# First attention: probabilities copied by transfers and turned in float32r between weight products

## The chip, the cores and the metric

One core of a Trainium2 chip runs the whole kernel as one program. The metric is device time in microseconds (us), the median of several executions. The kernel is written engine by engine: TensorE (PE), VectorE (DVE), ScalarE (ACT), GpSimd (POOL) and SyncE (SP, which issues nearly all transfers) each run their own list of instructions in the order in which it is written, and wait for each other by semaphores.

## What is computed

Two blocks over 256 tokens of width 1024, all in float32: a first block (chunked band attention, MLP, a recurrent layer, MLP) and a second one (three mixers side by side). The change touches the attention of the first block only:

```python
def chunked_band_attention(h, w_qkv, w_o, rel_table):
    qkv = jnp.einsum('bsd,de->bse', h, w_qkv).reshape(B, S, 3, N_HEADS, HEAD_DIM)
    ...
        s = jnp.einsum('bqhd,bkhd->bhqk', q_c, k_band).astype(jnp.float32) * scale + bias
        s = jnp.where(key_pos[None, None, None, :] >= 0, s, NEG_INF)
        p = jax.nn.softmax(s, axis=-1).astype(v_band.dtype)
        return jnp.einsum('bhqk,bkhd->bqhd', p, v_band)
    ...
    return jnp.einsum('bsd,de->bse', o, w_o)
```

There are 16 heads of 64 columns. The kernel takes them as 8 pairs; for one head the scores are 256 queries by 256 keys, of which a 128x384 area is needed: 128x256 for the second half of the queries and 128x128 for the first.

## The kernel before

**Weights.** All weights pass in tiles of 1 MB through a ring of five buffers `raw`, in the order of `plan()`. ScalarE copies a half tile to `hi` as float32r (L852, the high part, rounded), VectorE subtracts it from `raw` and leaves the low part `lo` in the place of `raw` (L1379). A weight product is made of high times (x high, x low), 512 columns, L338, and low times x high, 256 columns, L346. A tile that yields features has two halves of 8 + 8 such products, `half(name, i, 0, ...)` into bank 0 and `half(name, i, 1, ...)` into bank 1. ScalarE copies the second 256 columns of a bank to `bt` (`second`, L883), and VectorE adds them to the first (`joined`). SP issues the load of tile u (`load`, L2073) when tile u - 5 has been used up (`tile_end`).

**The attention loop** (L568 to L587 on TensorE, L985 on ScalarE, L1500 on VectorE) has nine rounds, j = 0 to 8, one for each tile of `ATTN_TILES`: `wk` 1, `wq` 1, `wk` 2, `wq` 2, `wk` 3, `wq` 3, `wo` 0, 1, 2. Round j makes the first half of its tile, then the weighing of pair j - 2, the scores of pair j, the turn of the first head of pair j - 1, the second half of the tile, and the turn of the second head of pair j - 1. One pair goes this way:

- `pair_scores` (L548): both heads' scores, float32, to banks 4 and 6.
- VectorE (L1512) takes scores and bias to `L[e]`, e = 0 or 1 the head of the pair, with the row minimum of the negated sum. It waits there for the scores and for the turn that last read `L[e]` (`full["turn", i - 2]`). The list then goes on with `joined`, `o_low` (first head) or a low part of `mem` (second head), and the end of the softmax.
- ScalarE (L937, `soft`) makes the exponentials and their sums in place; VectorE (L1449, L1452) takes the reciprocal and scales, and counts `p_made`.
- `turn` (L494 to L499): three 128x128 blocks of `L[e]` are turned over by TensorE against `ident` in float32, into bank 5.
- ScalarE copies the bank to `PT[e]` (L942, `turned_pair`), after `second` and the copy of the last weighing (`oh`) in its round.
- `pair_av` (L559): `v` times `PT[0]` and `PT[1]` to bank 7; it waits for both copies. ScalarE copies bank 7 to `oh` (L993), VectorE takes the rest to `ol` (L1498) and frees the bank.

In each half round ScalarE first cuts half a tile that comes two tiles later (`at_half`, L852), VectorE half of the next tile (L1379). From round 4 on ScalarE also squares a part of `mem` at the end of its half round (L890, L894). Pair 7 is turned in round 8 and weighed behind the loop.

SP runs through the tiles (L2088): `load(u_)` and, behind the load of `wo` 0, that of `h` (1 MB, L2094). Nothing else is issued on its queue in these rounds.

Of the kernel before, what the change touches and what calls it, by code (L numbers as in the profile page):

```python
# [8 lines left out]
P = 128  # L9
# [3 lines left out]
F32 = mybir.dt.float32  # L13
F32R = mybir.dt.float32r
ALU = mybir.AluOpType
ACT = mybir.ActivationFunctionType
AX = mybir.AxisListType.X

RAW, HIS, BT = 5, 3, 3
# [71 lines left out]
def build(nc, A, out):  # L91
    ctx = ExitStack()

    def sem(name):
        return ctx.enter_context(nc.semaphore(name))
# [11 lines left out]
    toep_in, toep2_in, toep_cut = [sem(f"toep_in{i}") for i in range(4)], sem("toep2_in"), sem("toep_cut")  # L107
    first_in, warm_set, kq_scaled, q_scaled, mk_scaled, tok_made = (
        [sem(f"first_in{i}") for i in range(5)], sem("warm_set"), sem("kq_scaled"), sem("q_scaled"), sem("mk_scaled"), sem("tok_made"))
    eps_set, v_step, a_step = sem("eps_set"), sem("v_step"), sem("a_step")  # L110
    x_high, x_low = sem("x_high"), sem("x_low")
    sq_made, sq_added, rstd_made = sem("sq_made"), sem("sq_added"), sem("rstd_made")
# [40 lines left out]
    def slot(name, i, free=(NC, S), dt=F32, off=0):  # L153
        return place(name, o_slot[i] + off, free, dt)

    def small(name, free, dt=F32):
        n = 4
        for f in free:
            n *= f
        return place(name, region((n + 31) // 32 * 32), free, dt)  # L160

    vec = small("vec", [NV])
    ones = small("ones", [P])
    ident = small("ident", [P])
    gmask = small("gmask", [P])
    o_sq = region(4 * 1024)
    o_tmp = region(5 * 1024)
# [31 lines left out]
    q, k, v = slot("q", 5), slot("k", 6), slot("v", 7, [2, D])  # L199
    oh, ol = slot("oh", 10, dt=F32R), slot("ol", 11, dt=F32R)  # L200
    T = slot("T", 8, [16, 256])
    gw = slot("gw", 14, [2, NC, P])
    both = [place(f"both{i}", o_tmp + 2048 + 1536 * i, [384]) for i in range(2)]
    mk, mv = slot("mk", 3), slot("mv", 4, [2, D])
# [66 lines left out]
    def pe():  # L271
        PE = nc.tensor
# [266 lines left out]
        def pair_scores(j):  # L539

            p.wait_ge(kq_scaled, 4 * (j // 2) + 2 + j % 2)
            if j == 0:
                p.wait_ge(q_scaled, 1)
            done = [fill(("s", 2 * j + e), (4, 6)[e]) for e in range(2)]
            for a, b, n, c in ((P, S, S, 0), (0, P, P, 256)):
                for e in range(2):
                    r = slice(64 * e, 64 * e + 64)
                    m = PE.matmul(bank[(4, 6)[e]][:, c:c + n], q[r, j, a:b], k[r, j, 0:n], start=True, stop=True, skip_group_check=True)  # L548
                    if c:
                        m.then_inc(done[e], 1)  # L550
# [12 lines left out]
        def wo(i, cs=(0, 1)):  # L563
            for k_ in range(2):
                p.wait_ge(freed[7], free["av", 2 * i + k_][1])
                rows("wo", i, 4, oh[:, 2 * i:2 * i + 2, :], ol[:, 2 * i:2 * i + 2, :], cs, (k_,), 0 if len(cs) == 1 else 1)

        for j in range(9):  # L568
            name, i = ATTN_TILES[j]
            if name == "wo":  # L570
                wo(i, (1,))
            else:
                half(name, i, 0, X2, 0)
            if j >= 2:
                pair_av(j - 2)
            if j < 8:
                pair_scores(j)
            if j:
                turn(2 * j - 2, CAUSAL)
            if j == 8:  # L580
                turn(15, CAUSAL, 4)
            if name == "wo":
                wo(i, (0,))
            else:
                half(name, i, 1, X2, 1)
            if 0 < j < 8:
                turn(2 * j - 1, CAUSAL)  # L587
        pair_av(7)
        total("mem", 7)
        wo(3)  # L590
# [241 lines left out]
    def act():  # L832
# [25 lines left out]
        def at_half(name, i, j):  # L858
            hi_to(2 * (T_OF[name, i] + HIS - 1) + j + 1)
# [117 lines left out]
        for j in range(2):  # L977
            second("wq", j, scale=0.125)

        def turned_pair(n):  # L980
            if n >= 2:
                a.wait_ge(*full["av", n // 2 - 1])
            turned(n, 384)

        for j in range(9):  # L985
            name, t = ATTN_TILES[j]
            for e in range(2):
                at_half(name, t, e)
                if name != "wo":
                    second(name, 2 * t + e, scale=0.125 if name == "wq" else 1.0)  # L990
                if e == 0 and j >= 2:
                    a.wait_ge(*full["av", j - 2])
                    ACTE.activation(oh[:, j - 2, :], bank[7][:, 0:S], ACT.Copy).then_inc(o_high, 1)  # L993
                if e == 0 and j:
                    turned_pair(2 * j - 2)
                if e and j:
                    turned_pair(2 * j - 1)
                if j < 8:
                    n = 2 * j + e
                    a.wait_ge(*free["s", n])  # L1000
                    soft(n, TT)
                if 4 <= j < 8:
                    square("mem", [mem[:, n, :] for n in range(NC)], 2 * (j - 4) + e)
# [358 lines left out]
    def dve():  # L1362
# [137 lines left out]
        for j in range(9):  # L1500
            name, t = ATTN_TILES[j]
            for e in range(2):
                at_half(name, t, e)
                if j < 8:
                    i = 2 * j + e
                    Lb, s_ = L[e], stat[:, i % 16, :]
                    d.wait_ge(*full["s", i])
                    d.wait_ge(toep_cut, i // 4 + 1)
                    if j:
                        d.wait_ge(*full["turn", i - 2])  # L1510
                    for m, (c, f, b0) in enumerate([(0, 256, 0), (256, 384, 128)]):
                        x = DVE.tensor_tensor_reduce(out=Lb[:, c:f], in0=bank_of["s", i][:, c:f], in1=T[:, i, b0:256], scale=-1.0,  # L1512
                                                     scalar=3.4e38, op0=ALU.add, op1=ALU.min, accum_out=s_[:, m:m + 1])
                    x.then_inc(free["s", i][0], 1)
                if name == "wk":
                    joined(k[:, 2 * t + e, :], "wk", 2 * t + e)
                if name == "wq":
                    joined(q[:, 2 * t + e, :], "wq", 2 * t + e, scale=0.125)
                if e == 0 and j >= 2:
                    o_low(j - 2)  # L1520
                if e == 1 and j < 8:
                    split_low("mem", mem[:, j, :], mh, ml, "g_mem_2", j)
                if j < 8:
                    soft(i, TT)
# [540 lines left out]
    def sp():  # L2065
        SP = nc.sync
        s = Side(SP)

        def load(u_):
            name, i = PLAN[u_]  # L2070
            if u_ >= RAW:
                s.wait_ge(*tile_end[u_ - RAW])
            SP.dma_start(raw[u_ % RAW][:, :], A[name][i]).then_inc(raw_in[u_ % RAW], 16)  # L2073

        SP.dma_start(first[:, :], A["first"][:, 0:3 * S + 16]).then_inc(first_in[0], 16)
        SP.dma_start(second_[:, :], A["second"]).then_inc(first_in[1], 16)
        for k_ in range(3):
            SP.dma_start(front[k_][:, :], A["front"][:, k_, :]).then_inc(first_in[k_ + 2], 16)
        SP.dma_start(hx[:, 4:NC, :], A["xT"]).then_inc(x_in, 16)
        SP.dma_start(vec[:, :], A["vec"]).then_inc(vec_in, 16)  # L2080
        load(2)
        SP.dma_start(ones[:, :], A["ones"]).then_inc(ones_in, 16)
        SP.dma_start(ident[:, :], A["ident"]).then_inc(ident_in, 16)
        SP.dma_start(gmask[:, :], A["gmask"]).then_inc(gmask_in, 16)
        load(3)
        load(4)
        SP.dma_start(mem[:, :, :], A["memT"]).then_inc(mem_in, 16)
        for u_ in range(5, TILES):  # L2088
            load(u_)
            if 5 <= u_ < 9:  # L2090
                i = u_ - 5
                SP.dma_start(T[:, 4 * i:4 * i + 4, :], A["T"][:, 4 * i:4 * i + 4, :]).then_inc(toep_in[i], 16)
            if u_ == T_OF["wo", 0]:
                SP.dma_start(h[:, :, :], A["x"].rearrange("(s p) d -> p s d", p=P)).then_inc(h_in, 16)  # L2094
            if u_ == T_OF["w1_0", 8]:
                SP.dma_start(bo[:, :], bass.AP(A["bo"].tensor, 0, [[0, P], [1, D]])).then_inc(bo_in, 16)
            if u_ == T_OF["w1_1", 8]:
                SP.dma_start(gF[:, :], bass.AP(A["gF"].tensor, 0, [[0, P], [1, D]])).then_inc(gf_in, 16)
            if u_ == T_OF["wf", 0]:
                s.wait_ge(ox_gated, 4)  # L2100
                SP.dma_start(gP[:, :], bass.AP(A["gP"].tensor, 0, [[0, P], [1, D]])).then_inc(gp_in, 16)
        for n in range(4):
            s_, r = half_of(n // 2, n % 2)
            s.wait_ge(res_made, n + 1)
            SP.dma_start(out[s_ * P:(s_ + 1) * P, r], res[:, s_, r]).then_inc(out_done, 16)
        s.wait_ge(out_done, 4 * 16)
# [93 lines left out]
```

## Time and profile before

| | us |
|---|---|
| median of 3 runs (lowest, highest) | 976.76 (976.54, 977.17) |
| the profiled execution | 976.28 |
| its span, first to last instruction | 975.0 |
| TensorE busy | 968.3 |
| VectorE busy | 680.5 |
| ScalarE busy | 589.0 |
| nine rounds of the attention loop | about 40 to 110 us of the span |

Busy times count an instruction from start to end; on TensorE neighbours overlap, so the distance from one start to the next is the price of an instruction there, and its duration is longer. An idle time stands in brackets behind an instruction, with the engine or transfer that ended it.

### The profile page before, as it was taken

Reading aid. Unit: us, or ns where it says so; the run is one execution under the profiler, and the core shown is the slowest. Engines: PE = TensorE matmul, PEld = TensorE weight load, DVE = VectorE, ACT = ScalarE, POOL = GpSimd, SP = SyncE. Lnnn points to the kernel's source line nnn. Section 1 sums busy time; section 2 is a strip of 40 time slices with the busy share of each in tenths; the row PEclk is TensorE's granted clock in tenths of the full one; section 3 lists DMA queues with packets and bytes.
Section 4 is the critical chain, followed back from the end, with each engine's and each line's share of the span. In section 5 each row is a group of like instructions: output and inputs, shape, how many; then the busy total and the mean of one; then the engine's idle time right before and its main releaser. Section 6 shows DMA issues by size and latency. Waiting matters only on the chain.

```text
span 975.0 us, 13399 instructions
## 1 busy us (share of the span) xinstructions
PE 968.3 (99%) x5146; PEld 826.5 (85%) x5146; DVE 680.5 (70%) x1161; ACT 589.0 (60%) x1042; POOL 66.1 (7%) x80
## 2 busy tenths in 40 slices
PE   9999999999999999999999999999999999999997
PEld 6887788888888898888888888888888888988886
DVE  5887776665667789666665688778767554877564
ACT  6777755454456897645454466547876555684443
POOL 1323110000000242000000000000011000000000
PEclk9999999999999999999999999999999999999999
DMA  9753545655455445545555556455553544335551
GB/s 367 301 197 132 181 173 189 222 178 210 173 203 183 148 159 196 182 184 189 222 178 211 173 204 245 171 175 193 194 169 103 195 146 169 133 130 210 175 191 44
DMA packets 27119, 180.33 MB, mean 185 GB/s; under 512 B 2992, under 2 KB 3888, under 8 KB 6320
## 3 DMA queue, kind: packets, MB, share of 16 engines
q1 hardware_dynamic: 26336, 176.98, 50.8%
q0 software_dynamic: 288, 2.10, 0.6%
q8 instruction: 41, 0.67, 0.3%
q10 hardware_dynamic: 432, 0.39, 0.1%
q14 instruction: 22, 0.18, 0.0%
HBM read 178.41 MB, written 1.05 MB: 184 GB/s over the span
## 4 chain that ended last, share of the span: by engine, by line
PE 99%; DMA 1%; DVE 0%; ACT 0%; SPq 0%; issue 0%; DVEq 0%
PE bank L293 16%; PE bank L295 16%; PE bank L294 16%; PE bank L338 14%; PE bank L366 11%; PE bank L346 7%; PE bank L372 6%; PE bank L308 1%; PE bank L498 1%; PE bank L514 1%; PE bank L619 1%; PE bank L548 1%; PE bank L309 1%; PE bank L559 1%; DMA front<-in_front 1%; PE bank L434 0%
## 5 line engine op out<-in xcount | busy, mean ns | idle before, releaser
L1379 DVE TENSOR_TENSOR lo<-raw,hi 128x1024 fp32r<-128x1024 f32 x318 | 376.0, 1230 | 20.1 <-ACT hi L852 19.9
L852 ACT ACTIVATE hi<-raw 128x1024 fp32r<-128x1024 f32 x318 | 320.2, 1050 | 100.1 <-PE bank L295 98.2
L338 PE MATMUL bank<-X,hi 128*128 128x512 f32 x536 | 141.8, 397 | 0.0
L883 ACT ACTIVATE bt<-bank 128x256 f32<-128x256 f32 x135 | 51.2, 382 | 140.6 <-PE bank L372 66.3
L366 PE MATMUL bank<-X,hi 128*128 128x512 f32 x480 | 118.8, 390 | 0.0
L338 PEld LDWEIGHTS bank<-X,hi 128*128 128x128 f32 x536 | 96.7, 189 | 16.9
L366 PEld LDWEIGHTS bank<-X,hi 128*128 128x128 f32 x480 | 90.2, 188 | 17.6
L1393 DVE TENSOR_TENSOR zr<-bank,bt 128x256 f32<-128x256 f32 x64 | 27.2, 424 | 108.4 <-ACT bt L883 108.4
L293 PE MATMUL bank<-hi,zh 128*128 128x512 f32 x256 | 100.0, 390 | 0.0
L295 PE MATMUL bank<-hi,zl 128*128 128x512 f32 x256 | 99.8, 390 | 0.0
L294 PE MATMUL bank<-lo,zh 128*128 128x512 f32 x256 | 99.6, 389 | 0.0
L346 PEld LDWEIGHTS bank<-X,lo 128*128 128x128 f32 x536 | 73.1, 190 | 5.4
L346 PE MATMUL bank<-X,lo 128*128 128x256 f32 x536 | 74.7, 282 | 0.0
L293 PE MATMUL bank<-hi,X 128*128 128x512 f32 (+1 forms) x176 | 67.9, 386 | 0.0
L295 PE MATMUL bank<-hi,X 128*128 128x512 f32 (+1 forms) x176 | 66.9, 380 | 0.0
L294 PE MATMUL bank<-lo,X 128*128 128x512 f32 (+1 forms) x176 | 66.8, 380 | 0.0
L372 PEld LDWEIGHTS bank<-X,lo 128*128 128x128 f32 x480 | 61.5, 191 | 2.3
L372 PE MATMUL bank<-X,lo 128*128 128x256 f32 x480 | 62.3, 283 | 0.0
L295 PEld LDWEIGHTS bank<-hi,zl 128*128 128x128 f32 x256 | 48.1, 188 | 10.4
L294 PEld LDWEIGHTS bank<-lo,zh 128*128 128x128 f32 x256 | 48.1, 188 | 10.2
L293 PEld LDWEIGHTS bank<-hi,zh 128*128 128x128 f32 x256 | 48.2, 188 | 8.9
L1027 ACT ACTIVATE zh<-zf 128x256 fp32r<-128x256 f32 x64 | 26.6, 415 | 21.3 <-DVE zf L1550 21.3
(349 smaller groups left out, 1546.5 us busy)
## 6 DMA issues: line engine op xcount, KB each, us to landing
raw<-in_w SPq DMA_DIRECT2D x64, 1024.0 KB, 4.7
raw<-in_rin SPq DMA_DIRECT2D x8, 1024.0 KB, 4.7
raw<-in_wk SPq DMA_DIRECT2D x4, 1024.0 KB, 10.3
raw<-in_wq SPq DMA_DIRECT2D x4, 1024.0 KB, 8.3
raw<-in_wo SPq DMA_DIRECT2D x4, 1024.0 KB, 4.9
raw<-in_mk SPq DMA_DIRECT2D x4, 1024.0 KB, 4.7
raw<-in_mv SPq DMA_DIRECT2D x4, 1024.0 KB, 4.7
raw<-in_rout SPq DMA_DIRECT2D x4, 1024.0 KB, 4.7
```

The source lines that it names most:

```text
L293: PE.matmul(o, ah, bh, start=start, stop=False)
L294: PE.matmul(o, ah, bl, start=False, stop=False)
L295: return PE.matmul(o, al, bh, start=False, stop=stop)
L338: return PE.matmul(bank[b][:, :], wh[:, c:c + P], x[:, k_, :, :].rearrange("p a b -> p (a b)"), start=k_ == 0, stop=k_ == NC - 1, skip_gro ...
L346: PE.matmul(bank[b][:, 0:S], wl[:, c:c + P], x[:, k_, 0, :], start=False, stop=False, skip_group_check=True)
L366: return PE.matmul(bank[banks[j]][:, :], wh[:, c:c + P], x[:, k_, :, :].rearrange("p a b -> p (a b)"), start=k_ == 0, stop=j == 1 and k_ = ...
L372: return PE.matmul(bank[banks[j]][:, 0:S], wl[:, c:c + P], x[:, k_, 0, :], start=False, stop=j == 0 and k_ == NC - 1, skip_group_check=True)
L852: ACTE.activation(hi[u_ % HIS][:, c], raw[u_ % RAW][:, c], ACT.Copy).then_inc(hi_cut, 1)
L883: ACTE.activation(bt[n % BT][:, :], bank_of[key][:, S:2 * S], func, scale=scale, **kw).then_inc(bt_made, 1)
L1027: ACTE.activation(zh[i % 3][:, j, :], zf[c % 4][:, :], ACT.Copy).then_inc(z_high, 1)
L1379: DVE.tensor_tensor(lo[u_ % RAW][:, c], raw[u_ % RAW][:, c], hi[u_ % HIS][:, c].bitcast(F32), ALU.subtract).then_inc(lo_cut, 1)
L1393: DVE.tensor_tensor(dst, first, rest, ALU.add).then_inc(free[key][0], 1)
```

## The change

Seven pairs (0 to 6) no longer have their probabilities turned from `L[e]` in float32. SP copies `L[e]` to `Lt[e]`, a float32r tensor in a slot that is free then, by one transfer for each head (`move_pair`, 192 KB each). TensorE turns from there in float32r, against a float32r copy of `ident` that ScalarE makes once (`turner`), and these turns stand between weight products: the first head's at the end of the round behind its scores' round, into bank 5, the second head's between the fifth and the sixth product of the next round's first half, into bank 7. The scores now come before the weighing in a round. ScalarE makes both copies to `PT` in the first half of the round that weighs the pair, before `second`. VectorE waits for the copy to `Lt[e]` (`p_moved`) where it waited for a turn. SP places the two copies of pair j ahead of the load that follows the first load issued in round j + 1. Pair 7 is turned as before.

```diff
--- before.py
+++ after.py
@@ -107,6 +107,8 @@
     toep_in, toep2_in, toep_cut = [sem(f"toep_in{i}") for i in range(4)], sem("toep2_in"), sem("toep_cut")
     first_in, warm_set, kq_scaled, q_scaled, mk_scaled, tok_made = (
         [sem(f"first_in{i}") for i in range(5)], sem("warm_set"), sem("kq_scaled"), sem("q_scaled"), sem("mk_scaled"), sem("tok_made"))
+    turner_made = sem("turner_made")
+    p_moved = [sem(f"p_moved{e}") for e in range(2)]
     eps_set, v_step, a_step = sem("eps_set"), sem("v_step"), sem("a_step")
     x_high, x_low = sem("x_high"), sem("x_low")
     sq_made, sq_added, rstd_made = sem("sq_made"), sem("sq_added"), sem("rstd_made")
@@ -162,6 +164,7 @@
     vec = small("vec", [NV])
     ones = small("ones", [P])
     ident = small("ident", [P])
+    turner = small("turner", [P], F32R)
     gmask = small("gmask", [P])
     o_sq = region(4 * 1024)
     o_tmp = region(5 * 1024)
@@ -199,6 +202,7 @@
     q, k, v = slot("q", 5), slot("k", 6), slot("v", 7, [2, D])
     oh, ol = slot("oh", 10, dt=F32R), slot("ol", 11, dt=F32R)
     T = slot("T", 8, [16, 256])
+    Lt = [slot(f"Lt{e}", 4, [384], F32R, off=1536 * e) for e in range(2)]
     gw = slot("gw", 14, [2, NC, P])
     both = [place(f"both{i}", o_tmp + 2048 + 1536 * i, [384]) for i in range(2)]
     mk, mv = slot("mk", 3), slot("mv", 4, [2, D])
@@ -565,26 +569,42 @@
                 p.wait_ge(freed[7], free["av", 2 * i + k_][1])
                 rows("wo", i, 4, oh[:, 2 * i:2 * i + 2, :], ol[:, 2 * i:2 * i + 2, :], cs, (k_,), 0 if len(cs) == 1 else 1)
 
+        def turn_moved(j, e):
+
+            n = 2 * j + e
+            p.wait_ge(p_moved[e], 16 * (j + 1))
+            done = fill(("turn", n), (5, 7)[e])
+            for src, dst in CAUSAL:
+                m = PE.transpose(bank[(5, 7)[e]][:, dst:dst + P].bitcast(F32R), Lt[e][:, src:src + P], turner[:, :])
+            m.then_inc(done, 1)
+
+        p.wait_ge(turner_made, 1)
         for j in range(9):
             name, i = ATTN_TILES[j]
             if name == "wo":
-                wo(i, (1,))
+                for c in (0, 1):
+                    p.wait_ge(freed[7], free["av", 2 * i + c][1])
+                    rows("wo", i, 4, oh[:, 2 * i:2 * i + 2, :], ol[:, 2 * i:2 * i + 2, :], (1,), (c,), 0)
+                    if c == 0:
+                        turn_moved(j - 2, 1)
             else:
-                half(name, i, 0, X2, 0)
+                half(name, i, 0, X2, 0, range(0, 5))
+                if j >= 2:
+                    turn_moved(j - 2, 1)
+                half(name, i, 0, X2, 0, range(5, 8))
+            if j < 8:
+                pair_scores(j)
             if j >= 2:
                 pair_av(j - 2)
-            if j < 8:
-                pair_scores(j)
-            if j:
-                turn(2 * j - 2, CAUSAL)
             if j == 8:
+                turn(14, CAUSAL)
                 turn(15, CAUSAL, 4)
             if name == "wo":
                 wo(i, (0,))
             else:
                 half(name, i, 1, X2, 1)
             if 0 < j < 8:
-                turn(2 * j - 1, CAUSAL)
+                turn_moved(j - 1, 0)
         pair_av(7)
         total("mem", 7)
         wo(3)
@@ -977,6 +997,9 @@
         for j in range(2):
             second("wq", j, scale=0.125)
 
+        a.wait_ge(ident_in, 16)
+        ACTE.activation(turner[:, :], ident[:, :], ACT.Copy).then_inc(turner_made, 1)
+
         def turned_pair(n):
             if n >= 2:
                 a.wait_ge(*full["av", n // 2 - 1])
@@ -986,15 +1009,16 @@
             name, t = ATTN_TILES[j]
             for e in range(2):
                 at_half(name, t, e)
+                if e == 0 and j >= 2:
+                    turned_pair(2 * j - 4)
+                    turned_pair(2 * j - 3)
                 if name != "wo":
                     second(name, 2 * t + e, scale=0.125 if name == "wq" else 1.0)
                 if e == 0 and j >= 2:
                     a.wait_ge(*full["av", j - 2])
                     ACTE.activation(oh[:, j - 2, :], bank[7][:, 0:S], ACT.Copy).then_inc(o_high, 1)
-                if e == 0 and j:
-                    turned_pair(2 * j - 2)
-                if e and j:
-                    turned_pair(2 * j - 1)
+                if j == 8:
+                    turned_pair(14 + e)
                 if j < 8:
                     n = 2 * j + e
                     a.wait_ge(*free["s", n])
@@ -1507,7 +1531,7 @@
                     d.wait_ge(*full["s", i])
                     d.wait_ge(toep_cut, i // 4 + 1)
                     if j:
-                        d.wait_ge(*full["turn", i - 2])
+                        d.wait_ge(p_moved[e], 16 * j)
                     for m, (c, f, b0) in enumerate([(0, 256, 0), (256, 384, 128)]):
                         x = DVE.tensor_tensor_reduce(out=Lb[:, c:f], in0=bank_of["s", i][:, c:f], in1=T[:, i, b0:256], scale=-1.0,
                                                      scalar=3.4e38, op0=ALU.add, op1=ALU.min, accum_out=s_[:, m:m + 1])
@@ -2085,7 +2109,19 @@
         load(3)
         load(4)
         SP.dma_start(mem[:, :, :], A["memT"]).then_inc(mem_in, 16)
+        def move_pair(j):
+
+            for e in range(2):
+                if j:
+                    s.wait_ge(*full["turn", 2 * j - 2 + e])
+                s.wait_ge(p_made, 2 * j + e + 1)
+                SP.dma_start(Lt[e][:, :].bitcast(F32), L[e][:, 0:384]).then_inc(p_moved[e], 16)
+
         for u_ in range(5, TILES):
+            for j in range(7):
+                name, i = ATTN_TILES[j + 1]
+                if u_ == T_OF[name, i] + RAW:
+                    move_pair(j)
             load(u_)
             if 5 <= u_ < 9:
                 i = u_ - 5
```

## Rows read from the trace of the kernel before

**Rows 1.** The page: the span, and the chain that ended last by engine.
```profile
span 975.0 us, 13399 instructions
...
PE 99%; DMA 1%; DVE 0%; ACT 0%; SPq 0%; issue 0%; DVEq 0%
```

**Rows 2.** TensorE in order of time, round 2: start us, us, engine, line, operation, count.
```profile
53.57 1.87 PE L338 MATMUL bank<-X,hi 128*128 128x512 f32 x7
...
56.56 0.87 PE L559 MATMUL bank<-PT,v 128*64 128x256 f32 x8
57.36 0.92 PE L548 MATMUL bank<-k,q 64*128 64x256 f32 x8
58.22 0.55 PE L498 MATMUL bank<-ident,L 128*128 128x128 f32 x3
58.52 1.86 PE L338 MATMUL bank<-X,hi 128*128 128x512 f32 x7
...
61.41 0.49 PE L498 MATMUL bank<-ident,L 128*128 128x128 f32 x3
61.65 1.87 PE L338 MATMUL bank<-X,hi 128*128 128x512 f32 x7
```

**Rows 3.** The same view: round 0, and float32 turns in a row later.
```profile
39.75 1.77 PE L338 MATMUL bank<-X,hi 128*128 128x512 f32 x7
41.36 1.11 PE L346 MATMUL bank<-X,lo 128*128 128x256 f32 x8
42.31 0.39 PE L338 MATMUL bank<-X,hi 128*128 128x512 f32 x1
42.63 0.92 PE L548 MATMUL bank<-k,q 64*128 64x256 f32 x8
...
119.09 1.91 PE L514 MATMUL bank<-ident,h 128*128 128x128 f32 x16
```

**Rows 4.** VectorE in order of time: the first head's scores in rounds 2, 3, 4, 6.
```profile
58.94 0.42 DVE L1512 CUSTOM_DVE_ANT_0 L<-bank,T 128x256 f32<-128x256 f32 x1 [0.93 <-PE bank L498]
...
67.00 0.42 DVE L1512 CUSTOM_DVE_ANT_0 L<-bank,T 128x256 f32<-128x256 f32 x1 [0.98 <-PE bank L498]
...
75.12 0.42 DVE L1512 CUSTOM_DVE_ANT_0 L<-bank,T 128x256 f32<-128x256 f32 x1 [0.93 <-PE bank L498]
...
91.27 0.41 DVE L1512 CUSTOM_DVE_ANT_0 L<-bank,T 128x256 f32<-128x256 f32 x1
```

**Rows 5.** ScalarE in order of time: before round 0, then behind the cuts of tiles.
```profile
39.95 0.39 ACT L883 ACTIVATE bt<-bank 128x256 f32<-128x256 f32 x1 [1.76 <-PE bank L338]
40.23 1.05 ACT L852 ACTIVATE hi<-raw 128x1024 fp32r<-128x1024 f32 x1
...
64.96 0.36 ACT L883 ACTIVATE bt<-bank 128x256 f32<-128x256 f32 x1
...
81.44 0.36 ACT L883 ACTIVATE bt<-bank 128x256 f32<-128x256 f32 x1
...
98.06 0.36 ACT L993 ACTIVATE oh<-bank 128x256 fp32r<-128x256 f32 x1
...
106.47 0.49 ACT L942 ACTIVATE PT<-bank 128x384 f32<-128x384 f32 x1
106.86 1.05 ACT L852 ACTIVATE hi<-raw 128x1024 fp32r<-128x1024 f32 x1
```

**Rows 6.** SP's issues in order of time, round 2.
```profile
53.51 0.33 SPq L2073 DMA_DIRECT2D raw<-in_wo  x1
53.88 0.44 SPq L2094 DMA_DIRECT2D h<-in_x  x1
```

**Rows 7.** Transfers issued: count, KB each, us from issue to landing (these two; last stores).
```profile
raw<-in_wo SPq DMA_DIRECT2D x1, 1024.0 KB, 4.8
h<-in_x SPq DMA_DIRECT2D x1, 1024.0 KB, 6.9
...
out<-res SPq DMA_DIRECT2D x4, 256.0 KB, 2.0
```

## The prediction

> **What bounds the kernel now.** I read the profile's page first: TensorE is 99% of the chain that ended last [rows 1], and the 99% is spread over all weight products. So a microsecond that TensorE gains or loses inside the first attention should reach the end almost whole, unless a later stage takes it up; nothing in the page points to one. Then I read the stretch that the change touches, TensorE in order of time, one round of the loop over `ATTN_TILES` [rows 2], then its start [rows 3]. A round (j = 2 here) lasts 61.65 - 53.57 = 8.08 us: first half of a weight tile 2.99, `pair_av` 0.80, `pair_scores` 0.86, first turn 0.30, second half 2.89, second turn 0.24. TensorE waits for nobody in it. The partners come next. VectorE subtracts the scores into `L[0]` (L1512) 58.94 - 53.57 = 5.37 us after the round's start, and at 67.00 it had idled 0.98 us for the turn that frees `L[0]` [rows 4]: there is under 1 us of slack in its own loop. ScalarE makes the softmax's exponentials and then its cut of the next tile, and is free again at 64.96 [rows 5]. Last, SP's issues: the load of a tile leaves at 53.51, that is 0.06 us before the round begins, because it waits for the end of the tile before [rows 6].
>
> Below, S is the start of a round, and the gate is how long after S VectorE may overwrite `L[0]`.
>
> **The change part by part.**
>
> *Turns.* 14 turns of three 128x128 blocks leave the float32 blocks and go between weight products in float32r. In the trace a turn costs 0.30 us behind the scores and 0.24 us behind a weight product, and the first weight product that follows float32 work is late: a first half takes 2.99 us, while 8 products of 0.227 and 8 of 0.119 (1.61 us for seven, 0.95 us for eight, [rows 3]) make 2.77; some 0.10 of the rest is the step from product to scores (0.32 instead of 0.227, [rows 3]), 0.12 the step back. A round loses 0.30 + 0.24 + 0.12 = 0.66 us and gains two turns in float32r. No row shows one. From below three blocks cost half a 256-column product each, 3 x 0.06 = 0.18 us; from above 3 x 0.109 = 0.33 us, the pitch of the 16 float32 transposes in a row [rows 3] (1.91 us less the 0.27 of one, over 15). I take 0.24, today's price next to a product. The gain is 7 x (0.66 - 0.48) = 1.26 us, between 0 and 2.1. The Trainium skill's TensorE: Matmul & The Clock Gate, section Back-to-back issue gap, gives about 81 ns for a 128-column product with its weight load; three make an estimate of 0.243 us, with which the gain would be 1.2 us; no run here shows it in float32r.
>
> *The turner.* ScalarE copies `ident` to `turner` behind the second `wq` 0 copy, and TensorE waits for it ahead of round 0. That copy cannot begin before the product it reads has ended: it starts at 39.95, ScalarE's next instruction at 40.23 [rows 5]. With the turner there and 0.39 us long, TensorE goes on at 40.62 instead of 39.75 [rows 3]: 0.87 us, once, with everything else on TensorE queued behind it. Bounds 0.6 (a copy of half the columns and no handover) to 1.0.
>
> *The wait on `L`.* VectorE now waits for the copy of `L[0]` to `Lt[0]`, 192 KB, and behind VectorE's wait stand its lows of the next tile and the second head's softmax. SP issues the copy right behind the load of a tile, at S + 0.3. The load lands 4.8 us after its issue [rows 7]. How long a copy needs behind it I take from `h`, 1 MB issued 0.37 us after a load [rows 6] and landed 6.9 us after its issue [rows 7]: 53.88 + 6.9 = 60.78 against 53.51 + 4.8 = 58.31, so 2.47 us per MB and 0.46 us for 192 KB. The gate is -0.06 + 4.8 + 0.46 + 0.05 (an estimate for the handover) = 5.25 us, about today's 5.37. In round 2 the copy stands behind `h` as well: 60.78 + 0.46 - 53.57 = 7.67, with handover 7.7. For the copy itself there are bounds only, as no row shows a transfer inside SBUF: from below the same copy not queued, 2.0 us like a store of 256 KB [rows 7]; from above those 2.0 us spent behind the load's landing, a gate near 7.2. I take the value behind `h`, the nearest row of the same queue. SP's own waits (`p_made`, the turn before) end before the next tile does, so the loads behind them are not late.
>
> *The weighing of the pair (`pair_av`), which comes first.* Today ScalarE's copies to `PT` lie half a round or more ahead of it. In the new order both copies of a pair are made in the first half of the round that uses them, behind ScalarE's cut of the tile. From VectorE's 58.94 [rows 4] to the end of that cut 64.96 [rows 5] are 6.02 us; two copies need 0.39 + 0.49 (106.47 and 106.86, [rows 5]) and a handover of some 0.1: 7.0 us from the gate of one round until TensorE may weigh in the next. TensorE comes to it at S + 3.97: half 2.99 - 0.12, turn 0.24, scores 0.86. A round without a wait is 8.08 - 0.18 = 7.9 us. So the wait is
>
> gate + 7.0 - (length of the round before) - 3.97,
>
> and as a wait lengthens its own round, it spares the next one: two neighbours add up to gate - 4.87. Neither TensorE's order nor anything else covers this; TensorE's second half and all later work queue behind it.
>
> - Rounds 2 and 3 together: 7.7 - 4.87 = 2.8 us (round 1 is shorter by a turn, so both do wait).
> - Round 4: 5.25 + 7.0 - 9.2 - 3.97 is below zero.
> - Round 5: from round 4 on ScalarE squares `mem` before its cut, 75.12 to 81.44 [rows 4, 5] is 6.32 and the chain 7.25 or so: 0.6 us; round 6 nothing.
> - Round 7: 91.27 to 98.06 is 6.79 [rows 4, 5], chain 7.7: 5.25 + 7.7 - 7.9 - 3.97 = 1.1 us.
> - Round 8 has no scores, so TensorE arrives at 3.1: 5.25 + 7.7 - 9.0 - 3.1 = 0.85 us.
>
> That is 5.4 us. With a gate 0.3 lower to 0.5 higher it is 4.5 to 6.9.
>
> *The second bank* takes the second head's turn from bank 5 to bank 7, where the weighing's result lies; `o_low` has freed it a round earlier. Nothing. The head's first five products before the turn ask for the second low cut 0.4 us or more earlier than today; that wait (VectorE's 58.94 + 3.6) lies inside the wait for `PT` and costs nothing as long as the latter is there.
>
> **Sum.** +5.4 (waits for `PT`) + 0.87 (turner) - 1.26 (turns) = +5.0 us. The profiled execution took 976.28 us (span 975.0); it becomes 981.3. The median of the runs shown is 976.76, 0.48 above it, so I forecast 981.8. This case's own range is 4.5 + 0.6 - 2.1 = +3.0 to 6.9 + 1.0 - 0 = +7.9: 979.8 to 984.7.
>
> **Rivals.**
>
> *The copies do not queue behind the load.* Then they land 0.37 + 2.0 us after the load's issue, and the gate is the scores themselves, S + 4.1, under the 4.87 from which the waits begin. What is left is round 8's, 4.1 + 7.7 - 7.9 - 3.1 = 0.8 us: +0.8 + 0.87 - 1.26 = +0.4, 977.2, not slower in a way that can be measured. For it speaks only that no row shows a transfer inside SBUF, whose data need not come from where the load's do; against it, that `h` landed 2.47 us after the load in front of it, as one queue would. The Trainium skill's DMA: Bandwidth & Descriptors, section Queues, rings and completion order, says that on each DMA engine descriptors are taken in ring order, and that SP owns one row of rings; by that rule this rival falls and the sum stays at +5.0, and `h` agrees with its 2.47 us. 0.15.
>
> *Faster.* The same, with float32r turns at their lower bound and the turner hidden: -2.1 us, 974.7. It decides only where all three hold. 0.04.
>
> *The copy inside SBUF is slow.* With the upper bound of the gate, 7.2, rounds 2 and 3 wait 4.8 us, rounds 4 to 6 about 1.2 each, 7 and 8 about 2 each: 12.4 us, so +12, 988.8. For it speaks only that the row is missing. 0.16.
>
> **How the numbers follow.** The main case has 0.65 and gives 981.8. About 2 us (0.2%) is what a measurement of this kernel can tell from no change. Main case and slow copies lie above that: slower 0.81; the first rival and little else is within: same 0.15; faster 0.04. The range reaches from the first rival's 977 to 986.5, part of the way into the slow copies, and leaves out about 0.18.
>
> **What would show it.** In the profile of the changed kernel TensorE's idle time before the weighing (L559 today) should be named with ScalarE's `PT` as releaser, 5 to 6 us in total, most of it in rounds 2, 3, 7 and 8; a wait of 0.9 us for the turner ahead of round 0; VectorE should wait for a DMA into `Lt` where it waited for a turn; the copy should land about 5 us after its issue, and 7 in round 2; three float32r blocks should take 0.2 to 0.3 us, with no gap to the product behind them. I am wrong if the copies land within 3 us of their issue, if `PT` is ready when TensorE comes, or if turns in float32r are dearer than in float32.

## The result and the profile after

The kernel with the change takes 984.31 us (median of 6 runs, 983.57 to 984.50), the kernel before beside it 976.65 (6 runs, 976.32 to 977.17): 1.0078 times as long, with an interval of 1.0068 to 1.0089, or +7.66 us. 981.8 was forecast, in a range of 977.0 to 986.5. The profiled execution took 984.23 us.

Its page, the span and the chain that ended last by engine, answers to [rows 1]:

```profile
span 982.9 us, 13427 instructions
...
PE 93%; DMA 3%; ACT 2%; DVE 2%; issue 1%; SPq 0%; DVEq 0%
```

TensorE's share of the chain fell from 99% to 93%, and transfers, ScalarE and VectorE stand in the chain now. The waits view of the kernel after, 40 to 122 us (who waits, for what; sum in us, times, longest), says where:

```profile
DVE L L1536 <- DMA Lt<-L: 8.1, 6, 2.3
...
PE bank L563 <- ACT PT L962: 4.3, 5, 1.2
...
PE bank L350 <- DVE lo L1403: 1.5, 2, 0.9
...
PE bank L342 <- ACT turner L1001: 0.9, 1, 0.9
```

TensorE in order of time in the kernel after, for [rows 2, 3] (L563 is the weighing, L552 the scores, L578 a moved turn, L350 a low product):

```profile
39.76 0.39 PE L342 MATMUL bank<-X,hi 128*128 128x512 f32 x1
41.02 1.17 PE L342 MATMUL bank<-X,hi 128*128 128x512 f32 x4 [0.87 <-ACT turner L1001]
...
57.42 0.38 PE L350 MATMUL bank<-X,lo 128*128 128x256 f32 x1 [0.94 <-DVE lo L1403]
...
60.78 0.87 PE L563 MATMUL bank<-PT,v 128*64 128x256 f32 x8 [0.56 <-ACT PT L962]
...
66.94 0.39 PE L350 MATMUL bank<-X,lo 128*128 128x256 f32 x1 [0.60 <-DVE lo L1403]
...
70.30 0.87 PE L563 MATMUL bank<-PT,v 128*64 128x256 f32 x8 [0.55 <-ACT PT L962]
...
74.00 0.36 PE L578 MATMUL bank<-turner,Lt 128*128 128x128 f32 x3
74.20 1.17 PE L342 MATMUL bank<-X,hi 128*128 128x512 f32 x4
75.21 0.75 PE L350 MATMUL bank<-X,lo 128*128 128x256 f32 x5
...
78.30 0.87 PE L563 MATMUL bank<-PT,v 128*64 128x256 f32 x8
...
87.37 0.87 PE L563 MATMUL bank<-PT,v 128*64 128x256 f32 x8 [0.87 <-ACT PT L962]
...
104.80 0.87 PE L563 MATMUL bank<-PT,v 128*64 128x256 f32 x8 [1.16 <-ACT PT L962]
...
113.10 0.87 PE L563 MATMUL bank<-PT,v 128*64 128x256 f32 x8 [1.15 <-ACT PT L962]
```

The rounds, from the first product of one to the first product of the next, read from the same view of both kernels (us):

| round | 0 | 1 | 2 | 3 | 4 | 5 | 6 | 7 | 8 | to the next stage |
|---|---|---|---|---|---|---|---|---|---|---|
| before | 6.64 | 7.18 | 8.08 | 8.09 | 8.09 | 8.08 | 7.98 | 8.12 | 7.49 | 76.57 |
| after | 6.71 | 7.09 | 9.88 | 9.50 | 8.01 | 9.07 | 7.94 | 9.45 | 8.79 | 83.26 |
| difference | +0.07 | -0.09 | +1.80 | +1.41 | -0.08 | +0.99 | -0.04 | +1.33 | +1.30 | +6.69 |

The last column runs from round 0's first product to the first one of the `mem` weights behind the loop, and is called the loop below. The step from the last product ahead of round 0 to the first of round 0 grew by 1.03 us (39.76 to 41.02, 1.26 where products stand 0.23 apart). These two make 7.72 us, and the kernel is 7.66 slower. From the first `mem` product to the end of the span both kernels take the same, 858.7 us before and 858.6 after (975.0 - 116.32 and 982.9 - 124.28): nothing behind the loop gives any of it back or adds to it.

One link of the chain, from the chain of waits of the kernel after, 40 to 127 us (start, us, what), rounds 4 and 5; pieces under 0.23 us are left out:

```profile
74.19 0.33 SPq L2097
74.61 5.29 DMA Lt<-L
80.07 0.43 DVE L L1536
80.78 0.38 issue
81.16 0.58 ACT L L957 x3
82.00 0.23 issue
82.23 0.28 DVE L L1476
82.52 1.13 DVE lo L1403
83.65 0.34 DVE L L1536
84.24 0.35 ACT L L957
84.65 0.57 ACT L L957 x3
85.22 0.31 ACT sq L914
85.53 0.95 ACT hi L872
86.48 0.76 ACT PT L962 x2
87.37 0.87 PE bank L563 x8
```

This is the path of the forecast with every station on it: the copy leaves behind a load, VectorE may overwrite `L[0]` when it has landed, then comes VectorE's list with the softmax, ScalarE's cut, the two copies to `PT`, and the weighing of the next round. The chain goes this way three times, from the copies at 56.32, 74.61 and 91.69. The copy at 48.30 stands ahead of the first of them: it holds up VectorE's scores, and the softmax behind these releases the copy at 56.32.

The issues of the kernel after, us from issue to landing, for [rows 7]: the load and the first head's copy of round 4, `h` and the first head's copy of round 2, and the second head's copy of round 3, which was issued at 69.31, shortly before the load in front of it landed (64.69 + 5.3 = 69.99):

```profile
raw<-in_wo SPq DMA_DIRECT2D x1, 1024.0 KB, 5.2
Lt<-L SPq DMA_DIRECT2D x1, 192.0 KB, 5.3
...
h<-in_x SPq DMA_DIRECT2D x1, 1024.0 KB, 7.7
Lt<-L SPq DMA_DIRECT2D x1, 192.0 KB, 6.8
...
Lt<-L SPq DMA_DIRECT2D x1, 192.0 KB, 2.1
```

The same transfer takes 2.1 us when the load in front of it has nearly landed and 5.3 right behind a load: it is not slow, it queues.

### The profile page after: what moved, and what is told of

It is laid out like the page before. It is cut to its first block, busy times and chain, and to the rows that moved or that the text cites. A ratio compares the mean times of both kernels' runs of the same rounds, so it can differ in the third digit from the quotient of the medians.

```text
span 982.9 us, 13427 instructions
## 1 busy us (share of the span) xinstructions
PE 968.6 (99%) x5146; PEld 826.2 (84%) x5146; DVE 680.5 (69%) x1161; ACT 588.0 (60%) x1043; POOL 66.2 (7%) x80
## 4 chain that ended last, share of the span: by engine, by line
PE 93%; DMA 3%; ACT 2%; DVE 2%; issue 1%; SPq 0%; DVEq 0%
PE bank L297 16%; PE bank L299 16%; PE bank L298 15%; PE bank L342 13%; PE bank L370 11%; PE bank L350 6%; PE bank L376 6%; DMA Lt<-L 2%; PE bank L312 1%; PE bank L518 1%; PE bank L639 1%; ACT L L957 1%; PE bank L313 1%; DMA front<-in_front 1%; PE bank L502 1%
## 5 line engine op out<-in xcount | busy, mean ns | idle before, releaser
L350 PEld LDWEIGHTS bank<-X,lo 128*128 128x128 f32 x536 | 74.0, 190 | 8.0 <-DVE lo L1403 1.9
L350 PE MATMUL bank<-X,lo 128*128 128x256 f32 x536 | 76.2, 282 | 1.5 <-DVE lo L1403 1.5
L957 ACT ACTIVATE L<-L,stat 128x256 f32<-128x256 f32 (+1 forms) x56 | 25.5, 456 | 27.7 <-DVE stat L1536 17.0
```

Source lines behind the costliest of these rows:

```text
L350: PE.matmul(bank[b][:, 0:S], wl[:, c:c + P], x[:, k_, 0, :], start=False, stop=False, skip_group_check=True)
L957: i = ACTE.activation(Lb[:, c:e], Lb[:, c:e], ACT.Exp, scale=-1.0, bias=s_[:, m:m + 1], accum_out=s_[:, 2 + m:3 + m])
```

## The experiments

The theory is that of the prediction: a copy queued behind a load sets when VectorE may go on, and five stations later (softmax, low cut, second softmax, ScalarE's cut, copies to `PT`) that sets when TensorE may weigh. The rivals are that the copies are slow by themselves, that ScalarE's order or `h` is the cause, and that the turns are dear. "Loop" is the time defined above; the last column is the median less that of the kernel before, run beside it.

| kernel | edit | median us (lowest to highest, runs) | ratio, interval | loop | against before |
|---|---|---|---|---|---|
| before | | 976.65 | 1 | 76.57 | |
| after | | 984.31 (983.57 to 984.50, 6) | 1.0078, 1.0068 to 1.0089 | 83.26 | +7.66 |
| e1 | turner made earlier | 983.71 (983.32 to 983.79, 4) | 1.0071, 1.0056 to 1.0086 | 83.31 | +7.25 |
| e2 | first copy ahead of the load | 979.67 (978.99 to 980.23, 6) | 1.0031, 1.0019 to 1.0043 | 78.13 | +3.21 |
| e3 | `h` two tiles earlier | 983.87 (983.16 to 984.13, 4) | 1.0074, 1.0057 to 1.0091 | 82.01 | +7.41 |
| e4 | `PT` ahead of the cut | 981.71 (981.45 to 982.57, 4) | 1.0053, 1.0038 to 1.0068 | 80.35 | +5.25 |
| e7 | e1 and e2 | 978.01 (977.49 to 978.71, 10) | 1.0016, 1.0007 to 1.0026 | 78.22 | +1.66 |
| e9 | e7, turns in float32 | 978.40 (977.01 to 978.84, 10) | 1.0018, 1.0009 to 1.0028 | 78.58 | +2.05 |
| e6 | e7, no transfers | 977.54 (977.42 to 978.35, 10) | 1.0013, 1.0004 to 1.0023 | 77.75 | +1.19 |
| e8 | e7, `PT` first, turns together | 976.85 (976.00 to 977.68, 11) | 1.0004, 0.9995 to 1.0012 | 77.33 | +0.50 |
| e11 | e8, `h` earlier | 976.24 (975.57 to 978.42, 11) | 0.9999, 0.9990 to 1.0008 | 76.56 | -0.09 |

**e2, the first head's copy ahead of the load of its round.** It takes the queueing of that copy away. The load now leaves half a microsecond behind the copy (in round 4 the copy at 71.20, the load at 71.72); the second head's copy still goes behind the load.

```diff
-                if u_ == T_OF[name, i] + RAW:
-                    move_pair(j)
+                if u_ == T_OF[name, i] + RAW:
+                    move(j, 1)
+                if u_ == T_OF[name, i] + RAW - 1:
+                    move(j, 0)
```

> The changed kernel with SP's order turned: the first head's copy of a pair is issued ahead of the load of the same round instead of behind it (and so ahead of h in round 2); the second head's copy stays. My theory: the gate falls from 5.8 us (8.5 in round 2) to about 4.1 us behind the round's start, where the scores are ready; that is below 4.9, so the waits for PT vanish in rounds 2 to 6 and under 1 us each is left in rounds 7 and 8: 984.3 - 5 to 6 = 978.3 to 979.3 us. Rival 'the turns themselves, the split half and the extra transfers cost the time': no more than 1 us is saved, 983.3 to 984.3. Rival 'ScalarE's order alone makes PT late': the waits for PT stay, 983.5 to 984.3.

The loop falls by 5.13 us, the median by 4.6. Waits of e2, 38 to 125 us:

```profile
PE bank L563 <- ACT PT L962: 1.8, 3, 1.1
...
PE bank L342 <- ACT turner L1001: 0.9, 1, 0.9
DVE L L1536 <- DMA Lt<-L: 0.7, 1, 0.7
```

VectorE's waits for a copy shrink from six (8.1 us) to one (0.7), the low products wait no more, and five waits for `PT` become three, the longest of them round 8's. The transfers of e2 in round 3, the load and the first head's copy, us from issue to landing:

```profile
raw<-in_wo SPq DMA_DIRECT2D x1, 1024.0 KB, 5.0
Lt<-L SPq DMA_DIRECT2D x1, 192.0 KB, 2.1
```

In all seven rounds that copy lands 2.1 to 2.2 us after its issue now. So the place in the queue is the cause of most of the loss, and a copy inside SBUF is not slow. The median lies 0.4 us over the expectation: a wait of 0.25 us in round 3 was left that was not expected, and round 8's, 1.14, is over the 1 us allowed for it (round 7's is 0.39). Copies issued on another engine's queue were not tried.

**e3, `h` two tiles earlier,** so that round 2's copies stand behind one transfer less.

```diff
-            if u_ == T_OF["wo", 0]:
+            if u_ == T_OF["wo", 0] - 2:
                 SP.dma_start(h[:, :, :], ...
```

> The changed kernel with h loaded two tiles earlier, before the first copy is issued, so that round 2's copy stands behind one load only. My theory: the gate of round 2 falls from 8.5 to 5.8 us; the waits of rounds 2 and 3 (3.1 us together) fall to what round 1's gate leaves, about 1.8; round 4, which had no wait, gets some of it back (up to 0.9) and round 5 loses as much: -1.0 to -1.5, 982.8 to 983.3 us. A rival that takes the waits to be a fixed price of each round: 984.3.

The loop falls by 1.25 us, as expected; the medians cannot tell the two kernels apart (the intervals overlap), and e3's lies 0.6 over the expectation. Waits of e3, 38 to 125 us:

```profile
DVE L L1536 <- DMA Lt<-L: 7.0, 6, 2.1
...
PE bank L563 <- ACT PT L962: 4.3, 6, 1.5
...
PE bank L350 <- DVE lo L1403: 0.9, 1, 0.9
```

The sum for `PT` is the same 4.3 us with one wait more: round 3 has none now, rounds 4, 5, 6, 7 and 8 have 0.57, 0.29, 0.45, 0.90 and 1.50 where rounds 5, 7 and 8 had them. A wait in one round spares the next, as the prediction's formula says, so that taking one away shifts those behind it. A fixed price of each round would not do that.

**e4, ScalarE's copies to `PT` ahead of its cut,** which takes one station out of the chain.

```diff
             for e in range(2):
-                at_half(name, t, e)
                 if e == 0 and j >= 2:
                     turned_pair(2 * j - 4)
                     turned_pair(2 * j - 3)
+                at_half(name, t, e)
```

> The changed kernel with ScalarE's two copies to PT ahead of its cut of the next tile in the round, not behind it. My theory: the chain from the gate to the weighing shrinks by the cut, 0.95 us (7.0 to 6.05); the pairs of rounds lose about that each, and rounds 2 and 3 keep the wait of round 2's late gate: waits of 3.5 to 4.3 instead of 6.5 us, 981.5 to 982.5. Rival 'only the transfers matter' (the queue as such): 984.3. If ScalarE's order were all of it: 978 or below.

The loop falls by 2.91 us, and the median lies within the expectation. Waits of e4, 38 to 125 us:

```profile
PE bank L350 <- DVE lo L1403: 1.9, 2, 1.0
...
PE bank L563 <- ACT PT L962: 1.1, 2, 0.9
PE bank L342 <- ACT turner L1001: 0.9, 1, 0.9
DVE L L1536 <- DMA Lt<-L: 6.7, 4, 2.1
```

The wait for `PT` goes from 4.3 to 1.1. Rounds 2 and 3 no longer wait for it; what is left there is the wait for VectorE's low cut, 0.94 and 0.95 us (0.94 and 0.60 in the kernel after), which the new order of ScalarE's work does not remove. VectorE still waits 6.7 us for the copies, so e4 cures one consequence and e2 the cause.

**e1, the copy to `turner` made behind `inverse_root("mix0")`,** earlier in ScalarE's list, and **e7, e1 and e2 together** (the same edit on e2).

```diff
         inverse_root("mix0")
+        a.wait_ge(ident_in, 16)
+        ACTE.activation(turner[:, :], ident[:, :], ACT.Copy).then_inc(turner_made, 1)
...
-        a.wait_ge(ident_in, 16)
-        ACTE.activation(turner[:, :], ident[:, :], ACT.Copy).then_inc(turner_made, 1)
```

> The changed kernel with one edit: ScalarE copies ident to turner some 10 us earlier, ahead of the high parts of mem, so that TensorE finds it ready. My theory (7.7 us of loss = a wait for the turner of 0.9 to 1.0 us, waits of the weighing for PT and of the low products of about 6.5 us that begin at the gate, less a gain of about 0.5 us): TensorE goes from the wq 0 product to round 0 without a gap, 983.3 us (-1.0), waits in rounds 2, 3, 5, 7, 8 unchanged. Rival 'the loss is in the turns themselves': the same, as the turner's wait is seen in the trace either way. A rival that the wait is taken up later: 984.3, no change.

> Both edits that worked by the trace in one kernel: the first head's copy ahead of the load, and the turner made early. My theory: the two add up, as the turner's wait lies ahead of the loop and the gate in it: 979.7 - 1.0 = 978.6 us, with waits for PT left in rounds 7 and 8 (about 1.5 us) and 0.2 in round 3. Rival 'what TensorE gains ahead of the loop it waits for in the loop': 979.7.

In both the wait ahead of round 0 is gone from the trace and the loop is as long as without the edit (83.31 against 83.26, 78.22 against 78.13). By medians the edit gives 0.4 us in e1 and 1.55 between e2 and e7 (each against the kernel before on its own chip), so the medians alone do not settle whether it gives the 1.0 expected. The profiled executions of the kernel after and of e1 differ by 0.5 us in when TensorE's first `sq,ones` product starts (28.4 and 28.9); from that product to the end e1 is 0.9 us shorter, and e7 is 1.0 shorter than e2. That agrees with the named wait of 0.87 and the 1.03 from start to start. The median of e7 lies 0.6 us under its expectation.

**e9, e7 with the moved turns in float32** at the same places, against `ident`.

```diff
-                m = PE.transpose(bank[(5, 7)[e]][:, dst:dst + P].bitcast(F32R), Lt[e][:, src:src + P], turner[:, :])
+                m = PE.transpose(bank[(5, 7)[e]][:, dst:dst + P], Lt[e][:, src:src + P].bitcast(F32), ident[:, :])
```

> The price of float32r in a turn by itself: the kernel with the first head's copy ahead of the load and the early turner, but with the 14 moved turns made in float32 (the same Lt read as float32, against ident) at the same places between weight products. By the changed kernel's trace a turn in float32r costs 0.20 us and makes the next product 0.10 late; by the trace of before one in float32 costs 0.24 and 0.12. My theory: 14 x 0.06 = 0.8 us more where TensorE does not wait, and so 0.6 to 0.8 us above its neighbour, 979.2 to 979.4. Rival 'float32 work between float32r products costs a change of mode of its own': 2 us or more above.

TensorE in e9, the second head's turn of round 5 and the products behind it:

```profile
80.10 0.49 PE L578 MATMUL bank<-ident,Lt 128*128 128x128 f32 x3
80.34 0.71 PE L342 MATMUL bank<-X,hi 128*128 128x512 f32 x2
80.89 0.52 PE L350 MATMUL bank<-X,lo 128*128 128x256 f32 x3
```

The same in e7:

```profile
80.18 0.37 PE L578 MATMUL bank<-turner,Lt 128*128 128x128 f32 x3
80.38 0.70 PE L342 MATMUL bank<-X,hi 128*128 128x512 f32 x2
80.92 0.52 PE L350 MATMUL bank<-X,lo 128*128 128x256 f32 x3
```

A turn costs 0.24 us in float32 and 0.20 in float32r, and the two products behind it take 0.55 and 0.54, where two of 0.227 make 0.455: the late product follows a turn of either type. What makes it late was not tried. A round without a wait lasts 8.12 to 8.14 us in e9 and 8.02 in e7. In float32r all seven rounds' turns are worth 0.4 us of the loop here, as longer rounds spare some of the waits. The medians lie 0.4 apart in overlapping ranges, less than the 0.6 to 0.8 expected, and the 2 us or more of the rival did not come.

**e6, e7 without transfers:** VectorE writes the scaled probabilities itself, in float32r, to two pairs of `Lt`.

```diff
-                i = DVE.tensor_scalar(Lb[:, c:e], Lb[:, c:e], s_[:, 4 + m:5 + m], None, ALU.mult)
+                dst = Lb[:, c:e] if to is None else to[:, c:e]
+                i = DVE.tensor_scalar(dst, Lb[:, c:e], s_[:, 4 + m:5 + m], None, ALU.mult)
...
-                        d.wait_ge(p_moved[e], 16 * j)
+                        d.wait_ge(p_made, i - 1)
```

> No transfers at all: VectorE writes the scaled probabilities straight to Lt in float32r (rounded, which changes the result's precision), two sets of Lt, and L is free as soon as it has been scaled; early turner; turns, splits and ScalarE's order as in the changed kernel. My theory: the gate is the scores (S + 4.1), as with the copy ahead of the load: waits only in rounds 7 and 8, 978.0 to 978.6 us. Rival 'the turns themselves and the split halves cost the time': 983.

The loop is 0.47 us shorter than e7's and the median half a microsecond under the expectation, with waits of 0.40 and 1.12 us for `PT` left in rounds 7 and 8. So well-placed transfers cost half a microsecond of the loop in all; the 1.52 us of waits left cover the 1.18 us by which its loop is still longer than that of the kernel before (77.75 against 76.57).

**e8, e7 with `PT` first and both turns at the end of a round,** six blocks in a row with one late product, the first half unsplit, and **e11, e8 with `h` two tiles earlier.**

```diff
-                half(name, i, 0, X2, 0, range(0, 5))
-                if j >= 2:
-                    turn_moved(j - 2, 1)
-                half(name, i, 0, X2, 0, range(5, 8))
+                half(name, i, 0, X2, 0)
...
                 turn_moved(j - 1, 0)
+                turn_moved(j - 1, 1)
```

> The version that I expect to be the best: first head's copy ahead of the load, early turner, ScalarE's copies to PT ahead of its cut, and both turns of a pair one behind the other at the end of a round, so that the first half of a tile is no longer split. My theory: no wait is left but some 0.3 us in round 8; the second turn no longer makes a product late, so a round loses 0.5 us to turns where the kernel before loses 0.66: 7 x 0.16 = 1.1 us less than the kernel before, and 0.3 us of waits: 975.5 to 976.2 us, within 0.2% of the kernel before. Rival 'the second turn of a pair now comes too early for its copy': waits for a transfer on TensorE, 978 or more.

> The version with both turns at the end of a round, copy ahead of the load, early turner and copies to PT first, and now h loaded two tiles earlier, so that the second head's copy of round 2 no longer stands behind h. Its trace without this edit showed one wait of TensorE for that copy, 1.06 us, and one of 0.46 us for PT in round 8. My theory: the first goes and nothing takes its place, 976.85 - 1.1 = 975.7 us, 0.6 to 0.7 us below the kernel before, which is less than can be told from no change. Rival 'rounds 3 and 4 take the time back': 976.5 to 976.9.

TensorE in e8, the turns of rounds 2 and 3:

```profile
61.98 0.45 PE L578 MATMUL bank<-turner,Lt 128*128 128x128 f32 x3 [1.06 <-DMA Lt<-L]
...
69.78 0.62 PE L578 MATMUL bank<-turner,Lt 128*128 128x128 f32 x6
```

In round 2 the second head's copy stands behind `h`, and now TensorE waits for it directly, 1.06 us; its median lies 0.65 us above the upper end of the expectation. With `h` earlier (e11) that wait is gone, one of 0.20 us comes in round 3, and the loop falls by 0.77 to 76.56, the 76.57 of the kernel before. Its median is 976.24 against 976.33 for the kernel before beside it, 0.5 us over the expectation. With every wait but 0.7 us taken away (0.20 and round 8's 0.46), the change gives back what it costs and no more that can be measured: no version here beats the kernel before.

## Why the prediction came out as it did

The mechanism came as forecast: the copy lands behind the load, VectorE goes on late, and five rounds wait for `PT`. Three terms of the sum were mis-sized: the gate and with it the waits, the turns, and the turner.

**What bounds the kernel** held: what TensorE lost in the loop and ahead of it (7.72 us) reached the end whole.

**The turner** held with its place, its cause and the named wait (0.87); from start to start it is 1.03 us, 0.16 over the forecast and just over its upper bound of 1.0. The copy took 0.30 us instead of 0.39, and 0.25 us passed from its end at 40.77 to TensorE's product at 41.02, where the sum had no handover.

**The turns** missed, and the failing step is "0.12 the step back", put down to float32 work and so dropped for the new turns. A float32r turn has a late product behind it too: from 74.20 four products take 1.01 us, where four of 0.227 make 0.91. So two moved turns cost 2 x (0.20 + 0.10) = 0.60 us, not 0.48, against 0.66 before: the rounds that wait for nobody, 4 and 6, gain 0.08 and 0.04 instead of 0.18. Over the loop the waits below add 7.11 and the loop grew by 6.69, so the turns gave 0.42 us, which is 7 x (0.66 - 0.60), instead of 1.26. Three blocks took 0.20, less than the 0.24 taken: 67 ns for a block between products. The Trainium skill's TensorE: Matmul & The Clock Gate, section Back-to-back issue gap, gives about 81 ns for a 128-column product with its weight load, from which the prediction estimated 0.243 us; here the trace's 67 ns decides.

**The wait on `L`** held as a mechanism: VectorE's wait is named with the copies. The gate was taken too low: VectorE went on 6.06 us after S in round 1 and 5.73 to 5.88 in rounds 3 to 7 instead of 5.25, and 8.48 instead of 7.7 in round 2. The copy's own price behind a load was right: at 74.61 + 5.3 = 79.91 it lands 0.52 behind the load's 74.19 + 5.2 = 79.39 (forecast 0.46), and 0.44 behind `h` in round 2 (56.32 + 6.8 = 63.12 against 54.98 + 7.7 = 62.68). What failed is the term "4.8": a load with a copy queued behind it lands after 5.1 to 5.3 us, and `h` after 7.7 instead of 6.9. The handover, 0.16 us from 79.91 to VectorE's 80.07, was taken as 0.05. The copy did not always leave at S + 0.3 either: in rounds 2, 3 and 7 SP waited for the softmax and issued it 0.8 to 1.5 us after S. It still landed 0.4 us behind the transfer in front of it, so this cost nothing.

**The chain of 7.0 us** held: 53.79 to 60.78 is 6.99 and 63.30 to 70.30 is 7.00; from VectorE's 80.07 to 87.37 it is 7.30 (forecast 7.25), from 97.01 to 104.80 7.79 (7.7). For round 8 it is 8.13 instead of 7.7: ScalarE copied `oh` behind round 7's late weighing (105.71) and began the exponentials behind that, at 105.99, 0.3 us later than the 0.7 that it takes elsewhere from VectorE's start.

**The waits for `PT`** came in the five rounds forecast, 2, 3, 5, 7 and 8, and in no other. With the measured gates and chains, 4.10 for TensorE's way to the weighing (74.20 to 78.30, where 3.97 was taken) and 7.98 for a round without a wait, the prediction's formula gives 8.48 + 7.00 - 4.10 - 7.98 = 3.4 us for rounds 2 and 3, 5.87 + 7.30 - 8.01 - 4.10 = 1.06 for round 5 and 5.73 + 7.79 - 7.94 - 4.10 = 1.48 for round 7. In round 8, which has no scores, the weighing began 4.43 us after the start (108.67 to 113.10); without a wait it would have been 3.22, as round 6 takes 4.07 (91.28 to 95.35), of which 0.85 are scores. That is 1.21 late. The sum, 7.11 with rounds 2 and 3 read from their starts (1.86 + 1.50), stands against 5.4 and lies over the 6.9 that the prediction allowed. The profile's waits of TensorE name 5.8 of it (4.3 for `PT` and 1.5 for the low cut): idle is counted from an instruction's modelled end, and short stalls such as the 0.45 us from the turn at 100.68 to the next product, 0.20 elsewhere, are named only at the weight load of that product (0.23 us for the low cut).

**The low cut** held: its 0.94 and 0.60 us in rounds 2 and 3 are part of the sums that the formula gives and add nothing to them. Without the wait for `PT`, in e4, it is what is left in these rounds.

**The second bank and SP's queue** held: no wait on bank 7 is named, and from round 2 on the loads leave no later than a round's start (74.19 against 74.20 in round 4).

So +1.03 + 7.11 - 0.42 = 7.72, where 0.87 + 5.4 - 1.26 = 5.0 was forecast. Of the missing 2.7 us 1.7 are the waits, by the gate above all, 0.8 the turns and 0.2 the turner. That 984.3 still lies in the main case's own range, 979.8 to 984.7, is in part luck: waits and turner both came out above their upper bounds, and the range holds the result only because it let the turns gain nothing.

**The rivals.** That the copies do not queue behind the load falls by the 5.3 us against 2.1. The Trainium skill's DMA: Bandwidth & Descriptors, section Queues, rings and completion order, says that each DMA engine takes descriptors in ring order and that SP owns one row of rings. The trace agrees: each of the seven first-head copies landed 0.4 to 0.6 us behind the transfer in front of it. That a copy in SBUF is slow falls by the 2.1 us, and by e2. (The gate taken for it, "near 7.2", is 6.8 by its own terms, -0.06 + 4.8 + 2.0 + 0.05, so this rival was priced too high.) That it is faster falls with the waits.

## What to carry to other kernels

Here a small transfer issued behind a large one on the same queue landed just behind it, 0.4 to 0.6 us, even when it was issued a microsecond later. So place such a transfer by what its landing gates, not by when its source is ready: one place in SP's order decided about 5 of 7.7 us. When an engine's wait is moved from a near event to a transfer, follow the work behind that wait through every engine back to the critical one, and compare the way round with a full turn of the loop; if it is longer, a round waits, and its wait spares the next (rounds 5 and 7 here, but not 4 and 6). Price an operation that is put between products together with the product behind it, in the new form too.

## What the runs showed of the hardware that was not expected

- In rounds 1 and 3 to 7 a 1 MB load with a 192 KB copy queued behind it landed after 5.1 to 5.3 us. In rounds 1 to 8 of the kernel before the loads took 4.7 to 5.0, but for one of 5.7. `h` landed after 7.7 instead of 6.9. Moving the first head's copy ahead of the load does not take that back: in e2 the load takes 5.0 to 5.4 in rounds 2 to 7. The second head's copy is issued while the load is under way in both kernels; which of the copies delays it was not tried.
- The first 512-column products behind three turned blocks are about 0.1 us late in float32r as in float32. Six blocks in a row take 0.46 us (69.78 to 70.24 in e8).
- TensorE's first `sq,ones` product starts between 27.7 and 28.9 us in the profiled executions of these kernels, though none of the edits lies ahead of it in TensorE's work. This is more than several of the edits are worth; what makes it was not tried.
